# Placing four weight splits and one load anew between attention and feed-forward in a hybrid encoder block

### Which function is being tuned?

```python
h = rmsnorm(x, norm_mix_pre)                      # x: 1024 tokens x 1024, float32
proj = h @ w_in                                   # q, k, v, gates for both head groups
gla_out = gla_mixer(...)                          # gated linear attention, 4 heads, chunks of 64
# dsa_mixer: an indexer scores all keys, the 256 best are kept, then
logits = jnp.where(valid, q @ k_sel.T * 128 ** -0.5, -jnp.inf)
dsa_out = softmax(logits) @ v_sel                 # 4 heads of 128
mixed = jnp.concatenate([gla_out, dsa_out], -1) @ w_out
x = x + rmsnorm(mixed, norm_mix_post)
hf = rmsnorm(x, norm_ffn_pre) @ w_ff1             # 1024 x 4096
ff = jnp.square(jax.nn.relu(hf)) @ w_ff2          # 4096 x 1024
x = x + rmsnorm(ff, norm_ffn_post)
```

### What does the change do?

GpSimd makes the low part of WO0 ahead of its wait for the own block's scores, not after the gate's last product. It also makes the low part of WO3, which VectorE made. VectorE makes three feed-forward low parts (F1_0a, F1_0b, F1_1a) ahead of the post-norm weights, not two. The load of the fourth feed-forward chunk, F1_1b, is issued ahead of the wait for `o_t_ready` (the turned output of linear attention), no longer after it and the load of F1_2a.

```diff
 LOW_ON = {n: "G" for n in CHUNKS}
-for _n in ("IQ", "KG", "WO3"):
+for _n in ("IQ", "KG"):
     LOW_ON[_n] = "V"
@@ sync
             sp.wait_ge(q["s_ready"], 1)
             load(CHUNKS[FF_FIRST + 2])
             load(CHUNKS[FF_FIRST + 1])
+            load(CHUNKS[FF_FIRST + 3])
             sp.wait_ge(q["o_t_ready"], 1)
             load(CHUNKS[FF_FIRST + 6])
-            for i in (3, 4, 5, 7):
+            for i in (4, 5, 7):
                 load(CHUNKS[FF_FIRST + i])
@@ gpsimd
             pool.wait_ge(q["silu_log"], 1)
             pool.tensor_tensor(r_neg[:], r_neg[:], r_log[:], ALU.add).then_inc(q["silu_sum"], 1)
+            low("WO0")
             pool.wait_ge(q["attn_evac"], 1)
             pool.affine_select(out=attn_m[:], in_=attn_m[:], compare_op=ALU.is_ge, fill=0.0, base=0,
                                pattern=[[0, 4], [1, P]], channel_multiplier=-1).then_inc(q["attn_masked"], 1)
             pool.wait_ge(q["silu_exp"], 1)
             pool.tensor_tensor(r_val[:], o_gla[:], r_neg[:], ALU.mult).then_inc(q["silu_done"], 1)
-            low("WO0")
             low("WO1")
             low("WO2")
+            low("WO3")
@@ vector
             mix_low(1, 6)
-            low("WO3")
             ff_low = [n for n in CHUNKS[FF_FIRST:] if LOW_ON[n] == "V"]
...
-            low_upto(FF_FIRST + 1)
+            low_upto(FF_FIRST + 2)
```

### What did one profiled run look like?

One profiled execution on the slowest core, in us unless ns is written; L12 is line 12 of the kernel. 1 busy time (PEld: TensorE's weight loads), 2 busy tenths in 40 slices (PEclk: granted clock), 3 DMA queues, 4 the chain that ended last, 5 costly groups with the idle time before them and its releaser, 6 DMA issues.

```text
span 277.7 us, 3688 instructions; the slowest of 8 cores (272.9 to 277.7 us)
## 1 busy us (share of the span) xinstructions
PE 254.5 (92%) x1404; PEld 217.0 (78%) x1404; DVE 217.6 (78%) x294; ACT 179.9 (65%) x237; POOL 95.8 (34%) x75
## 2 busy tenths in 40 slices
PE   0599999999999899999999999999999999999981
PEld 0599999979889888764677878888888888888760
DVE  1379968787999999999767579899998779687643
ACT  3699607875664552048777777959888777876711
POOL 0000033885648798989642990000000000000000
PEclk9999999999999999999999999999999999999998
DMA  7999974004044334999810397779999999999102
GB/s 119 353 322 320 334 235 156 1 1 153 0 135 179 143 153 163 309 304 294 309 59 13 151 345 250 221 263 358 302 340 338 352 336 345 349 347 347 41 0 78
DMA packets 10015, 61.21 MB, mean 220 GB/s; under 512 B 1114, under 2 KB 1548, under 8 KB 3468
## 3 DMA queue, kind: packets, MB, share of 16 engines
q1 hardware_dynamic: 9996, 60.97, 65.6%
HBM read 60.44 MB, written 0.52 MB: 220 GB/s over the span
## 4 chain that ended last, share of the span: by engine, by line
PE 49%; DMA 22%; ACT 10%; DVE 8%; POOL 7%; issue 2%; DVEq 0%; SPq 0%; ACTq 0%
DMA raw<-in_F_5a 10%; PE ps L396 9%; PE ps L398 9%; PE ps L397 9%; DMA raw<-in_F_7a 6%; POOL ring_lo L1148 5%; DMA w_gv<-in_GV 4%; PE ps L441 4%; PE ps L443 4%; PE ps L450 4%; DVE more_lo L1283 3%; DMA raw<-in_XT 3%; ACT more_hi L821 3%; PE ps L418 3%; PE ps L545 2%
## 5 line engine op out<-in xcount | busy, mean ns | idle before, releaser
L821 ACT CAST ring_hi<-raw 128x2048 fp32r<-128x2048 f32 x30 | 56.7, 1909 | 10.9 <-DMA raw<-in_F_6b 2.6
L1283 DVE TENSOR_TENSOR ring_lo<-raw,ring_hi 128x2048 fp32r<-128x2048 f32 x21 | 47.7, 2289 | 8.0 <-ACT ring_hi L821 8.0
L1148 POOL TENSOR_TENSOR ring_lo<-raw,ring_hi 128x2048 fp32r<-128x2048 f32 x9 | 41.7, 4637 | 7.4 <-ACT ring_hi L821 6.2
L1413 DVE TENSOR_SCALAR_CACHE_REDUCE junk<-scores,key 128x1024 bf16<-128x1024 f32 x32 | 40.9, 1279 | 1.1
L1283 DVE TENSOR_TENSOR more_lo<-raw,more_hi 128x2048 fp32r<-128x2048 f32 x12 | 27.2, 2289 | 5.3 <-ACT more_hi L821 5.2
L441 PE MATMUL ps<-ring_hi,xt_hi 128*128 128x340 f32 x64 | 21.8, 345 | 10.4 <-ACT xt_hi L829 10.4
L396 PE MATMUL ps<-ring_hi,xt_hi 128*128 128x256 f32 (+1 forms) x88 | 26.5, 301 | 1.0 <-ACT ak L829 1.0
L821 ACT CAST more_hi<-raw 128x2048 fp32r<-128x2048 f32 x12 | 22.7, 1910 | 5.0 <-DMA raw<-in_F_7a 2.3
L398 PE MATMUL ps<-ring_hi,xt_lo 128*128 128x256 f32 (+1 forms) x88 | 25.7, 293 | 0.0
L397 PE MATMUL ps<-ring_lo,xt_hi 128*128 128x256 f32 (+1 forms) x88 | 25.7, 292 | 0.0
L443 PE MATMUL ps<-ring_lo,xt_hi 128*128 128x340 f32 x64 | 21.6, 341 | 0.0
(11 more groups left out here) (281 smaller groups left out, 664.4 us busy)
## 6 DMA issues: line engine op xcount, KB each, us to landing
raw<-in_XN SPq DMA_DIRECT2D x3, 1024.0 KB, 6.2
raw<-in_WO SPq DMA_DIRECT2D x3, 1024.0 KB, 6.1
raw<-in_XT SPq DMA_DIRECT2D x2, 1024.0 KB, 14.3
raw<-in_DQ SPq DMA_DIRECT2D x2, 1024.0 KB, 6.2
w_gr<-in_GR SPq DMA_DIRECT2D x2, 1024.0 KB, 8.6
w_gv<-in_GV SPq DMA_DIRECT2D x2, 1024.0 KB, 13.2
raw<-in_F_0a SPq DMA_DIRECT2D x2, 1024.0 KB, 12.8
raw<-in_F_0b SPq DMA_DIRECT2D x2, 1024.0 KB, 6.2
```

Of the source, the lines that this page charges most:

```text
L821: act.copy(split_of(n)[0], raw_of(n)).then_inc(q["w_hi"], 1)
L1148: pool.tensor_tensor(lo, raw_of(n), hi.bitcast(F32), ALU.subtract).then_inc(q["low_g"], 1)
L1283: dve.tensor_tensor(lo, raw_of(n), hi.bitcast(F32), ALU.subtract).then_inc(q["low_v"], 1)
L1413: link(dve.tensor_scalar(junk[:], scores[:], thr, None, ALU.is_ge, ALU.add, accum_out=count[:]))
```

### How long did it take before?

| what | value |
|---|---|
| time, median of 3 runs | 277.51 us (277.47 to 277.75) |
| the profiled execution's own time | 279.43 us |
| its span, slowest core (core 0) | 277.7 us |
| spans of the 8 cores | 272.9 to 277.7 us |
| TensorE (PE) busy | 254.5 us, 92% |
| VectorE (DVE) busy | 217.6 us, 78% |
| ScalarE (ACT) busy | 179.9 us, 65% |
| GpSimd (POOL) busy | 95.8 us, 34% |
| GpSimd low parts, 128 x 2,048 | 9, mean 4,637 ns |
| VectorE low parts, 128 x 2,048 | 33, mean 2,289 ns in both groups |
| read from HBM | 60.44 MB, 220 GB/s over the span |

### What was predicted before the run?

The prediction took attention's end on VectorE and TensorE as the path, then weight loads pacing the feed-forward to 258 us. A +4.0 us delay less 1.6 us absorbed gave +2.4, or 279.9 us, with 8 in 10 for 278.2 to 281.4.

### What happened to the run time?

The edit cost 1.6% of the run time.

The changed kernel is slower: the ratio to the kernel before is 1.016, 95% interval 1.0124 to 1.0195. On the median of 277.89 us that the kernel before had over its six runs this is +4.4 us, or 282.3 us.

The account below looks back on a forecast made before the run.

Parts of the forecast that it names:

- The wait: Attention's end: first normalisation on VectorE waits for GpSimd's early low part, ending near 148.8, not 144.4; TensorE's turn moves +4.0 us.
- one that had waited elsewhere: The VectorE scaling at 61.38, 0.77 us against 0.49 for its twin, ended 0.28 us after a GpSimd add.
- The gain taken off: Near the kernel's end: 1.6 us of TensorE idle time is absorbed, as later loads move too.
- up to 258 us: Feed-forward: the weight loads were said to set TensorE's pace until 258 us.
- Sum: +4.0 - 1.6 = +2.4, or 279.9 us: Whole kernel: +4.0 us for TensorE's delayed turn of the probabilities, less 1.6 us of idle time absorbed near the end.
- The range, up to 281.4 us: Whole kernel: 8 in 10 for a time of 278.2 to 281.4 us.
- 3.99 us for 2.29: VectorE instruction at 164.53, 3.99 us, began during GpSimd's three low parts, ended 2.15 us after them: read as a wait.
- 0.77 us for 0.49: VectorE scaling at 61.38 against its twin at 66.59, both operands in SBUF: read as the same wait for GpSimd.

### Why was the prediction right in direction and too small?

The main cause of the loss is one moved instruction: the low part of WO0, put into GpSimd's idle time, made VectorE's first normalisation of the probabilities wait. It took 5.03 us in place of 0.76, on the path, and TensorE, idle for 4.25 us behind it, then worked for a while at half its clock. Moved alone, it made the kernel slower by a ratio of 1.0176; put back alone, in the otherwise changed kernel, it left 1.0033 of the 1.016.

- **The wait: right.** The prediction said that the normalisation, a scaling from SBUF to SBUF like one that had waited elsewhere, waits for the GpSimd instruction under way, that it would end about 0.6 us after the low part, and that TensorE's turn of the probabilities would move by +4.0 us. Measured: it ended 0.55 us after, and the turn moved by +3.81 us. With the same work on GpSimd cut in four instructions the two normalisations took 1.77 and 1.57 us, and the ratio was 1.0023. The Trainium skill, "SBUF — State Buffer", section "Who interferes with whom", states it as an exclusive lock on a pair of ports that VectorE and GpSimd share, held for a whole instruction; the trace agrees: GpSimd's instruction, 0.08 us ahead, took its usual 4.56 us, and the normalisation ended 0.55 us after it. It also says that a VectorE instruction with at most one SBUF input, outside the two-port modes, doesn't contend; the trace agrees, as a 128x512 difference with one operand in PSUM took 0.69 us in the midst of GpSimd's low parts of 155.74 to 164.86, and 0.69 us with GpSimd idle:

```profile
156.54 0.69 DVE L1467 TENSOR_TENSOR prob_lo<-ps,prob_hi 128x512 fp32r<-128x512 f32 x1 [0.16 <-ACT prob_hi L1036]
...
192.86 0.69 DVE L1520 TENSOR_TENSOR ht_lo<-ps,ht_hi 128x512 fp32r<-128x512 f32 x1 [1.19 <-ACT ht_hi L1106]
```

  But operands in SBUF alone are not enough for a wait. In the kernel before, the search for the 256 best keys counts scores with 32 VectorE instructions that read and write SBUF alone. They ran while GpSimd made several low parts, such as the one at 91.22, and every one took 1.28 us. The first three lines are timelines, the last is the summary of that source line (shortest, median, longest in ns):

```profile
91.22 4.61 POOL L1148 TENSOR_TENSOR ring_lo<-raw,ring_hi 128x2048 fp32r<-128x2048 f32 x1 [1.82 <-ACT ring_hi L821]
92.21 1.28 DVE L1413 TENSOR_SCALAR_CACHE_REDUCE junk<-scores,key 128x1024 bf16<-128x1024 f32 x1
93.97 1.28 DVE L1413 TENSOR_SCALAR_CACHE_REDUCE junk<-scores,key 128x1024 bf16<-128x1024 f32 x1
...
L1413 DVE TENSOR_SCALAR_CACHE_REDUCE junk<-scores,key x32: 1278/1279/1282, 71.1 to 125.7; 128x1024 bf16<-128x1024 f32 x32
```

- **The gain taken off: right in size, by luck.** TensorE's idle time near the end, some 1.6 us, was to be absorbed since all that precedes, and the loads with it, came later. The feed-forward did take 91.38 us and not 93.16 up to its last product, -1.78 us on the slowest core, but the mean over the eight cores is -1.0, and the reason given is not borne out. With the early low part of WO0 alone, all came later by the same 3.8 us, and the feed-forward still took 91.56 to 93.27 us on the four cores of one die. With that low part put back alone, nothing ahead of the output projection came later, and six cores took 91.36 to 91.43. So the traces tie the gain to the other three moves, one profiled execution each; which of them brings it is not shown. Nor did the weight loads hold TensorE up before that, as the prediction had it up to 258 us: from 184 to 250 us TensorE was busy for 66.00 of 66 us in the kernel before.
- **The step that failed: "Sum: +4.0 - 1.6 = +2.4, or 279.9 us".** A term was missing. It counted TensorE's longer idle time as a mere shift and let the work behind it run at its old speed. In fact the granted clock fell after 4.25 us of idle time, to 0.73 and 0.59 in the two stretches of 5 us from 150 on, where the kernel before had 1.00. Twelve turns took 2.79 us for 1.50, and the way to the output projection 14.21 us for 12.28: +1.93 us on the slowest core, 1.1 to 2.1 over all. With the idle time filled by 17 products that nobody uses the clock stayed at 1.00, that way took 12.27 to 12.32 us on all cores, and a single run took 280.81 us, a ratio of 1.007. The Trainium skill, "TensorE: Matmul & The Clock Gate", section "What's actually happening", describes a gate that takes TensorE's clock to half when it has been idle; the trace agrees, with a granted clock of 0.50 in each microsecond from 153 to 159 on the slowest core, and 445 ns for the longest turn against 273 for the median.
- **The sum with the missing term**: 3.81 + 1.93 - 1.78 + 0.12 = +4.08 us, against +4.4 us by the ratio. The range, up to 281.4 us, left room for an error in the terms that it had, but not for this one.

What stays open: what each of the other three moves is worth. With WO0's low part behind the gate's last product they shorten the feed-forward, as said, but WO3's low part on GpSimd then costs a new wait, 17.6 us for 15.15 from the output projection to the feed-forward, and the ratio is 1.0033. The moves were not tried one by one.

### What carries over to other kernels?

Idle time on GpSimd is not free when VectorE, on the path beside it, has an instruction of a kind that GpSimd holds up. Here these were scalings from SBUF to SBUF and differences of two operands in SBUF; differences with an operand in PSUM, and the counting instructions of the search, were not held up. Look up, for each instruction on the path, what its like took elsewhere in the trace with GpSimd busy beside it: here 3.99 us for 2.29, and 0.77 us for 0.49, told the wait in advance, +4.0 us of delay against +3.81 measured. Where the work must go there, cut it into short instructions: in four pieces the ratio was 1.0023 and not 1.016. And price a new gap on TensorE as the gap plus slower products behind it, unless it stays short: 4.25 us brought the clock down on every core, and 1.8 us on none.

### What did the runs show of the hardware that was not expected?

- Two streams of SBUF-only work on VectorE and GpSimd hold each other up in both directions. With WO0's low part put back, one low part on GpSimd took 6.64 us in place of 4.58, while two on VectorE took 9.34 us in place of 4.50.
- An instruction that has waited seems quicker behind the wait than alone: the normalisation ended 0.54 to 0.56 us after GpSimd's instruction did, on all eight cores, and takes 0.75 us with GpSimd idle. The prediction had taken 0.6 us from a similar pair; why it is so is not shown, and spans on GpSimd are rough.
- Operands in SBUF alone don't make a VectorE instruction wait for GpSimd: the 32 counting instructions of the search took 1,278 to 1,282 ns, with GpSimd busy or not.
- The same idle time of 4.22 to 4.26 us cost the eight cores unequal amounts. In the core that lost least the way from the first turn to the output projection took 13.37 us, in the one that lost most 14.44, against 12.3 with the gap filled. The clock doesn't have to be low when TensorE resumes: on core 1, which lost 1.1 us, the turns began at 154.27 us at a granted clock of 1.00, and it stood at 0.50 from 155.5 to 158.5. On the slowest core it was at 0.50 from 153 us on, ahead of the first turn at 153.95.
